# A hybrid trunk kernel: token-shift share, softmax maximum, two inverse levels and norm scaling on ScalarE, S5 back-rotation sums as TensorE products

## Chip, cores and metric

The kernel runs on one core of one Trainium2 chip. The metric is the device time of one launch in microseconds, the median of several runs. Everything is float32.

## What is computed

Two residual layers over 256 tokens of width 1024. Each layer normalises its input, projects it once, and feeds four mixers of width 256: SSD (Mamba-2, chunks of 128), dilated softmax attention with normalised q and k, RWKV-7 and S5. The four outputs, three of them RMS-normalised and RWKV's by groups, are concatenated, projected and added. Layer 0 then has a dense SwiGLU of width 2816, layer 1 eight experts of that width, two per token. The parts that the change touches, cut from the reference:

```python
# RWKV-7: token shift, unit norm of the keys, group norm
prev = jnp.pad(pf, ((0, 0), (1, 0), (0, 0)))[:, :-1]
pf = pf + mu * (prev - pf)
...
kk = kk * lax.rsqrt(jnp.sum(kk * kk, axis=-1, keepdims=True) + 1e-12)
...
y = (y - mean) * lax.rsqrt(var + RWKV_GN_EPS)
# softmax of one branch
row_max = jnp.max(scores, axis=-1)
probs = jnp.exp(scores - row_max[..., None])
# S5: output of the complex state h
y = (jnp.einsum('gcp,sbgp->bsgc', c_re, h_re)
     - jnp.einsum('gcp,sbgp->bsgc', c_im, h_im))
# all RMS norms
y = xf * lax.rsqrt(jnp.mean(xf * xf, axis=-1, keepdims=True) + eps)
```

The RWKV recurrence is done by chunks of 128 tokens, each of which needs the inverse of a unit triangular 128 x 128 matrix per head.

## The kernel before

**Form.** The program is written by engine: a list of instructions for each of SyncE (weight reads), TensorE, ScalarE, GpSimd and VectorE, in program order, tied by semaphores called flags. `need(engine, flag, layer, i)` waits for the i-th event of a layer. `do(ins, flag)` issues an instruction and makes its own engine wait for its end, so an engine never overlaps two of its instructions; without a flag it counts on the engine's own chain. Nothing is planned by a tool: the order in each engine's list is written by hand in the layer loops at the end of each engine's block. A product lands in one of eight PSUM banks, used in the fixed rotation of `TILE_ORDER`; `acquire` waits until the bank's last reader (`READER`) has signalled, `has` waits until a tile is filled.

**Stages.** Per layer: norm and transposes; projections `fm(q)` (256 features x 256 tokens, 16 products of 128 x 256) with ScalarE copying each bank to SBUF; the mixers, interleaved; the output projection into four banks that stay taken; second norm; then the dense layer or the experts. Weights stream through a ring of eleven 512 KB slots, each refilled once its last product has run. Layer 0 has extra work: VectorE builds S5's rotation tables before the mixers and the attention's distance masks between them (`distance_masks`); for layer 1 GpSimd builds the tables at the end of layer 0's mixer.

**Token shift** (`rwkv_mix`, L1770 on): ScalarE has copied the bank into `rk`, one column to the right; VectorE subtracts neighbours for two tiles (L1772), then multiplies by mu and adds, tile by tile (L1774).

**S5.** Bank `bu` holds B u of a group pair j (0 to 7), real and imaginary. VectorE multiplies it by the tables `e_re`, `e_im` (L1992, L1993), GpSimd adds the four parts into `z5` (L1657, L1658), VectorE scans (L2010) and multiplies the result by the tables again (`s5_rotate_back`, same lines), GpSimd adds or subtracts them once more (L1665, L1666, flag `s5_h`), and TensorE multiplies by the padded C (`s5_output`, L968, 32 output rows per pair, two products per pair). The scratch `p5` holds two pairs, so VectorE's pair j waits for GpSimd's pair j-2. VectorE then adds the skip term (L2024).

**The inverse** (`rwkv_level`, `rwkv_x`, `rwkv_t`, `masked_level`): seven levels l, block size 2^l. GpSimd masks the off-diagonal blocks (L1641, seven per chunk), TensorE multiplies them by T transposed (tile X, L874), ScalarE copies X (L1395), TensorE forms the two updates (tiles TT at L884 and T at L889), VectorE adds them to `tt_` and `tm_` (L1902, L1905). The last level updates only `tt_`. Chunk 0's levels lie between the other mixers' work, chunk 1's in the second half.

**Norms.** TensorE or an accumulating Square sums squares; VectorE scales the sum by 1/n and adds eps (L1808 keys, L1947 q and k, L2034 S5, L1874 SSD, L1983 attention, L1922 group norm); ScalarE does Ln and Exp(-0.5 x) (L1358, L1359). In layer order the first chunk's levels on VectorE are followed by the small dt operations (`dt_rest`, L1832 to L1839), the squares of q and k (L1942) and SSD's inputs; ScalarE's list there is: copy X of level 5, logarithm for dt (L1466), copy of the q/k projection (L1380), copy X of level 6, and so on.

**Softmax** (`att_maximum`): VectorE reduces the row maximum (L1967) and subtracts it from the scores (L1968; 512 columns for the first token tile, 1024 for the second); ScalarE takes one Exp per token tile (L1482, L1485); VectorE multiplies by the pattern count (L1976), sums and divides.

## Time and profile before

| | |
|---|---|
| median of 3 runs | 1505.9 us (1505.44 to 1507.41) |
| the profiled execution | 1508.38 us |
| its span (first to last instruction) | 1506.7 us |
| TensorE busy | 1419.7 us (94%) |
| VectorE busy | 445.7 us (30%), 849 instructions |
| ScalarE busy | 187.0 us (12%), 410 instructions |
| GpSimd busy | 159.7 us (11%), 232 instructions |
| mean granted TensorE clock | 0.979 of 2.4 GHz |
| mixer of layer 0, dense layer | some 17 to 246 us, 246 to 487 us |
| mixer of layer 1, router and experts | some 487 to 709 us, 709 us to the end |

A busy share over the whole span says little here, since two thirds of it are matrix products. The chain of work leads back from the last instruction to what released each step; the busy table by stretch and the timelines of single engines show how full each engine is in the mixers. In timelines, a bracket holds the idle time before the instruction and what ended it; consecutive instructions of one line are merged with their count and summed length. Engine names in rows: PE TensorE, DVE VectorE, ACT ScalarE, POOL GpSimd.

### The profile page before, as it was taken

The numbers are of one execution on the slowest core, as the hardware profiler recorded it, in microseconds if no ns is written. First come the engines' busy times: TensorE is split into PE (matmuls) and PEld (weight loads), VectorE is DVE, ScalarE is ACT, GpSimd is POOL, SyncE is SP. The second block draws the span as 40 slices with busy tenths as digits, with TensorE's granted clock in tenths as the row PEclk, the third lists the DMA queues.
The fourth block names the chain that finished last, engine by engine and source line by source line (L and its number), as shares of the span: only waits on it lengthen the run. The fifth ranks groups of instructions, "written<-read, shape, count | busy, mean of one in ns | idle before, by whom it ended". The sixth has DMA issues, their size and how long they took to land.

```text
span 1506.7 us, 28763 instructions
## 1 busy us (share of the span) xinstructions
PE 1419.7 (94%) x12594; PEld 792.7 (53%) x12594; DVE 445.7 (30%) x849; ACT 187.0 (12%) x410; POOL 159.7 (11%) x232
## 2 busy tenths in 40 slices
PE   7878889999999998879899999999999999999998
PEld 6757764444444875765445345453453544535444
DVE  6998764000001388683210100200102001010010
ACT  2222221000001041321010000000000000000000
POOL 3432245000000215220000000000000000000000
PEclk9989999999999999999799999999999999999999
DMA  7311012544443331002399999999999999999996
GB/s 269 121 47 57 29 43 98 179 148 146 152 154 140 114 113 57 29 28 84 115 350 387 353 385 337 364 383 347 383 349 344 392 351 367 354 357 397 344 363 243
DMA packets 95730, 349.18 MB, mean 232 GB/s; under 512 B 10864, under 2 KB 10864, under 8 KB 95600
## 3 DMA queue, kind: packets, MB, share of 16 engines
q1 hardware_dynamic: 95600, 347.29, 62.2%
q8 instruction: 101, 1.65, 0.4%
q14 instruction: 29, 0.24, 0.0%
HBM read 346.20 MB, written 1.05 MB: 230 GB/s over the span
## 4 chain that ended last, share of the span: by engine, by line
PE 79%; DVE 17%; issue 2%; POOL 1%; ACT 1%; DMA 1%; DVEq 0%; SPq 0%; ACTq 0%; POOLq 0%
PE ps L1159 30%; PE ps L1197 15%; PE ps L1042 9%; PE ps L1065 5%; PE ps L737 3%; PE ps L1130 2%; PE ps L996 2%; PE ps L1118 2%; DVE arena L2010 1%; PE ps L1174 1%; DVE arena L1992 1%; PE ps L1026 1%; DVE arena L1993 1%; DVE arena L1889 1%; PE ps L884 1%
## 5 line engine op out<-in xcount | busy, mean ns | idle before, releaser
L1159 PE MATMUL ps<-ring,arena 128*32 128x512 f32 (+1 forms) x4608 | 463.7, 557 | 1.0 <-DVE arena L2226 0.7
L1159 PEld LDWEIGHTS ps<-ring,arena 128*32 128x32 f32 x4608 | 149.4, 110 | 299.2 <-issue 293.3
L1197 PE MATMUL ps<-ring,arena 128*32 128x256 f32 x4224 | 232.5, 379 | 0.0
L1197 PEld LDWEIGHTS ps<-ring,arena 128*32 128x32 f32 x4224 | 136.6, 110 | 91.8 <-issue 4.8
L2213 DVE TENSOR_TENSOR arena<-arena,ps 128x256 f32<-128x256 f32 (+1 forms) x72 | 27.8, 398 | 525.6 <-ACT arena L1537 525.6
L1042 PE MATMUL ps<-ring,arena 128*128 128x512 f32 x320 | 140.8, 593 | 2.8 <-DVE arena L2049 2.8
L737 PE MATMUL ps<-arena,ring 128*128 128x256 f32 x512 | 115.3, 385 | 0.0
L737 PEld LDWEIGHTS ps<-arena,ring 128*128 128x128 f32 x512 | 98.0, 193 | 17.5 <-issue 3.1
L1042 PEld LDWEIGHTS ps<-ring,arena 128*128 128x128 f32 x320 | 59.9, 190 | 75.2 <-issue 75.2
L1065 PE MATMUL ps<-ring,arena 128*128 128x512 f32 x176 | 77.2, 592 | 0.0
L2049 DVE TENSOR_TENSOR arena<-arena,ps 128x256 f32<-128x256 f32 x22 | 8.3, 417 | 202.1 <-ACT arena L1519 202.1
L1537 ACT ACTIVATE arena<-ps 128x256 f32<-128x256 f32 (+1 forms) x72 | 25.4, 366 | 264.0 <-PE ps L1159 263.9
L1531 ACT COPY arena<-ps 128x512 f32<-128x512 f32 (+2 forms) x48 | 19.4, 455 | 298.5 <-PE ps L1174 298.5
L1065 PEld LDWEIGHTS ps<-ring,arena 128*128 128x128 f32 x176 | 33.4, 190 | 41.6 <-issue 41.6
L1641 POOL TENSOR_TENSOR xh<-arena,lvl 128x512 f32<-128x512 f32 x28 | 38.9, 1389 | 109.0 <-ACT arena L1395 82.2
L996 PE MATMUL ps<-ring,arena 128*128 128x512 f32 x96 | 43.5, 596 | 3.3 <-DVE arena L1870 3.3
L884 PE MATMUL ps<-arena 128*128 128x128 f32 x192 | 29.9, 305 | 11.8 <-issue 10.7
L1130 PE MATMUL ps<-arena,xh 128*128 128x96 f32 x256 | 33.7, 295 | 2.1 <-DVE arena L2195 2.1
L884 PEld LDWEIGHTS ps<-arena 128*128 128x128 f32 x192 | 26.4, 211 | 16.4 <-issue 12.9
L874 PE MATMUL ps<-arena,xh 128*128 128x128 f32 x192 | 29.2, 300 | 5.7 <-DVE arena L1902 4.6
L1130 PEld LDWEIGHTS ps<-arena,xh 128*128 128x128 f32 x256 | 32.4, 209 | 2.7 <-DVE arena L2195 2.2
L874 PEld LDWEIGHTS ps<-arena,xh 128*128 128x128 f32 x192 | 26.4, 208 | 13.7 <-issue 12.1
(368 smaller groups left out, 1242.2 us busy)
## 6 DMA issues: line engine op xcount, KB each, us to landing
ring<-in_gu_moe SPq DMA_DIRECT2D x352, 512.0 KB, 6.7
ring<-in_d_moe SPq DMA_DIRECT2D x176, 512.0 KB, 7.2
ring<-in_mix_w SPq DMA_DIRECT2D x60, 516.0 KB, 4.4
ring<-in_gu_dense SPq DMA_DIRECT2D x44, 512.0 KB, 3.5
ring<-in_d_dense SPq DMA_DIRECT2D x22, 512.0 KB, 3.5
sw<-in_small_w SPq DMA_DIRECT2D x2, 928.0 KB, 10.1
x<-in_x SPq DMA_DIRECT2D x2, 512.0 KB, 4.7
out_x<-x SPq DMA_DIRECT2D x4, 256.0 KB, 3.2
```

The lines of the kernel that those rows point to most:

```text
L737: ins = mm(t[:, i * T:(i + 1) * T], w[:, k * P:(k + 1) * P], hT[:, k, :], start=(k == 0), stop=(k == KT - 1))
L874: ins = mm(t[:, h * P:(h + 1) * P], noff[:, l % 2, h, :], tt_[:, h, :] if l else ident[:], start=True, stop=True)
L884: ins = mm(t[:, h * P:(h + 1) * P], tm_[:, h, :], xs_[:, h, :], start=True, stop=True)
L996: ins = mm(ts[q], mixT[:, k, (q // 2) * P:(q // 2 + 1) * P], w[:, (q % 2) * 512:(q % 2) * 512 + 512], start=(k == WO_ORDER[0]), stop=False)
L1042: ins = mm(ps[:, DENSE_GU[b], :], hT[:, k, b * P:(b + 1) * P], w[:, kk_, :], start=(k == 0), stop=(k == KT - 1))
L1065: ins = mm(ps[:, DENSE_Y[2 * b + hf], :], avT[:, c % 3, b, f, :], w[:, hf * 512:(hf + 1) * 512], start=(c == 0 and f == 0), stop=(c == NC_ ...
L1118: ins = mm(ps[:, b, at:at + 256], GT[rows, tt, g, :], ys[rows, g, :], start=(g == 0), stop=(g == 2))
L1130: ins = mm(ps[:, r, i * CAP:(i + 1) * CAP], xh[:, tt, k * P:(k + 1) * P], G[:, tt, :], start=(tt == 0), stop=(tt == TT - 1))
L1159: ins = mm(o, xgT[:, k, cols(g)], m, start=(k == 0), stop=(k == KT - 1))
L1197: ins = mm(ps[cols(j), 4 + g, 0:256], stationary(q, u, g), w[:, 256 * j:256 * j + 256], start=(u == 0), stop=(u == D_UNITS - 1))
L1641: do(pool.tensor_tensor(noff[:, l % 2], nm, bc(lvl[:, l, :], [P, H, P], 1), ALU.mult), rk_off)
L2213: tt_op(av3[:, r, 0:n], sil3[:, r, 0:n], ps[:, r, n:2 * n], ALU.mult).then_inc(prod_ready.sem, 1)
```

## The change

1. *Token shift*: ScalarE writes (1 - mu) times the bank into `pf`, two instructions per projection with a per-partition scale, ahead of its copy; VectorE adds mu times the shifted tile in one instruction per tile. The subtraction goes. The table 1 - mu is built once at the start.
2. *Norm scaling*: `rsqrt` gives 1/n and eps to the Ln itself and reads the sum where it lies (banks for keys, S5, q and k). The seven VectorE operations and their flags go. q and k are two Ln/Exp pairs instead of one. ScalarE's first exponential waits for the eps constants.
3. *Softmax*: VectorE negates the maximum (4 columns) instead of subtracting it; ScalarE's Exp takes it as a bias, one instruction per head.
4. *Levels 5 and 6*: ScalarE copies the off-diagonal blocks straight from the banks into `tt_` and `tm_`, 32 or 64 partitions at a time; VectorE has no part in them.
5. *S5*: GpSimd's sums after the back-rotation go; TensorE does four products per pair with C real, C imaginary twice and minus C real. VectorE's first product goes to `p5b`, which now holds four pairs, the second back into `z5`. Pair 4 waits until TensorE has read the first four (`s5_read`). GpSimd's first two masks move ahead in its list, as it has nothing left between them.

The diff, cut to its core:

```diff
 def s5_output(layer, t, js):
-    for i, c in enumerate((cpad_re, cpad_im)):
+    for i in range(4):
         for j in js:
-            need(pe, s5_h, layer, j + 1)
+            need(pe, s5_back, layer, j + 1)
+            c, p = ((c_re, p5b[:, j % 4, 0, :]), (c_im, p5b[:, j % 4, 1, :]),
+                    (c_im, z5[:, j, 0, :]), (c_nre, z5[:, j, 1, :]))[i]
             r = slice(32 * (j % 4), 32 * (j % 4) + 32)
-            ins = mm(t[r, ...], c[:, j, :], z5[:, j, i, :], start=(i == 0), stop=(i == 1))
+            ins = mm(t[r, ...], c[:, j, :], p, start=(i == 0), stop=(i == 3))
+        if i == 1 and 7 not in js:
+            ins.then_inc(s5_read.sem, 1)
...
 def s5_rotate_back(layer, js):
     for j in js:
         if j == 0:
             need(dve, s5_z, layer, 8)
-        if j >= 2:
-            need(dve, s5_h, layer, j - 1)
-        s5_products(j, z5[:, j], s5_back)
+        if j == 4:
+            need(dve, s5_read, layer, 1)
+        do(tt_op(p5b[:, j % 4], z5[:, j], bc(e_re[:, j, :], [P, 2, T], 1), ALU.mult))
+        do(tt_op(z5[:, j], z5[:, j], bc(e_im[:, j, :], [P, 2, T], 1), ALU.mult), s5_back)
...
 (GpSimd)
-    for j in range(8):
-        need(pool, s5_back, layer, j + 1)
-        b = j % 2
-        do(pool.tensor_tensor(z5[:, j, 0, :], p5[:, b, 0, 0, :], p5[:, b, 1, 1, :], ALU.subtract))
-        do(pool.tensor_tensor(z5[:, j, 1, :], p5[:, b, 1, 0, :], p5[:, b, 0, 1, :], ALU.add), s5_h)
-        if j == 1:
-            masked_level(layer, 0, 0)
-            masked_level(layer, 0, 1)
+    masked_level(layer, 0, 0)
+    masked_level(layer, 0, 1)
...
 (ScalarE)
-def rsqrt(src, dst, f=None):
-    do(A(dst, src, ACT.Ln))
+def rsqrt(src, dst, n, eps, f=None, read=None):
+    do(A(dst, src, ACT.Ln, scale=1.0 / n, bias=eps), read)
     do(A(dst, dst, ACT.Exp, scale=-0.5), f)
...
+    for i in range(2 if q < 4 else 0):
+        do(A(pf[:, 2 * q + i, :], t[:, i * T:(i + 1) * T], ACT.Identity, scale=omu[:, layer, 2 * q + i:2 * q + i + 1]))
     do(act.copy(dst, v3(t, 2)), fm_out)
...
+def rwkv_merge(layer, c, l):
+    h = 2 ** l
+    t = v3(has(act, layer, ("TT", c, l)), H)
+    for r in range(0, P, 2 * h):
+        a = slice(r, r + h), slice(None), slice(r + h, r + 2 * h)
+        do(act.copy(tt_[a], t[a]), rk_ttm if r + 2 * h == P else None)
+    if l < 6:
+        t = v3(has(act, layer, ("T", c, l)), H)
+        for r in range(0, P, 2 * h):
+            a = slice(r + h, r + 2 * h), slice(None), slice(r, r + h)
+            do(act.copy(tm_[a], t[a]), rk_tm if r + 2 * h == P else None)
...
     rwkv_x(layer, 0, 5)
+    rwkv_merge(layer, 0, 5)
     need(act, dt_c, layer, 1)
     do(A(dtl, dtu, ACT.Ln), dt_d)
     evac_fm(layer, 8)
     rwkv_x(layer, 0, 6)
     bank_copy(layer, "xt", xs, ssd_xs, m=2)
+    rwkv_merge(layer, 0, 6)
...
-    do(A(a0, a0, ACT.Exp), att_e)
+    for h in range(H):
+        do(A(a0[:, h, :], a0[:, h, :], ACT.Exp, bias=amx[:, 0 * H + h:0 * H + h + 1]),
+           att_e if h == H - 1 else None)
...
     bank_copy(layer, "P1", pt1, att_pt, m=4)
     bank_copy(layer, "P2", pt2, att_pt, m=4)
+    rwkv_merge(layer, 1, 5)
     rwkv_x(layer, 1, 6)
     (squares of "ya")
+    rwkv_merge(layer, 1, 6)
...
 (VectorE)
 def rwkv_mix(layer, q):
-    do(tt_op(pf[:, m, :], rk[:, m, 0:T], rk[:, m, 1:1 + T], ALU.subtract))
     for i in (2 * q, 2 * q + 1):
-        do(stt(pf[:, i, :], pf[:, i, :], pp(layer, "mu", i, 1), rk[:, i, 1:1 + T], ALU.mult, ALU.add),
+        do(stt(pf[:, i, :], rk[:, i, 0:T], pp(layer, "mu", i, 1), pf[:, i, :], ALU.mult, ALU.add),
...
     do(dve.tensor_reduce(mx, a, AX.X, ALU.max))
-    do(tt_op(a, a, bc(mx, [P, H, n], 2), ALU.subtract), att_m)
+    do(ts(mx, mx, -1.0, None, ALU.mult), att_m)
...
-                rwkv_level(layer, 0, 5)
                 dt_rest(layer)
                 att_squares(layer)
-                rwkv_level(layer, 0, 6)
                 ssd_x(layer)
-                att_sums(layer)
...
                 rwkv_level(layer, 1, 4)
-                rwkv_level(layer, 1, 5)
-                rwkv_level(layer, 1, 6)
```

## Rows read from the trace of the kernel before

**Rows 1.** The page: the chain that ended last, by engine.

```profile
PE 79%; DVE 17%; issue 2%; POOL 1%; ACT 1%; DMA 1%; DVEq 0%; SPq 0%; ACTq 0%; POOLq 0%
```

**Rows 2.** Busy time by stretch: PE, PEld, DVE, ACT, POOL, granted clock, DMA.

```profile
96.00:119.00 23.00, 15.66 (x78) 9.49 (x77) 19.50 (x26) 2.62 (x4) 18.27 (x19) 0.78 0.00 1
...
246.00:487.00 241.00, 236.42 (x599) 107.04 (x597) 18.69 (x39) 21.14 (x47) 2.06 (x3) 1.00 0.45 149
...
562.00:588.00 26.00, 19.48 (x99) 12.64 (x99) 22.41 (x31) 2.62 (x4) 19.48 (x20) 0.87 0.00 0
...
636.00:674.00 38.00, 29.05 (x191) 23.20 (x187) 35.47 (x57) 6.45 (x15) 10.61 (x7) 0.96 0.09 28
674.00:709.00 35.00, 34.54 (x167) 22.30 (x168) 11.16 (x24) 6.70 (x20) 0.00 (x0) 1.00 0.19 60
```

**Rows 3.** Timeline of VectorE, layer 0: start, length, line, tiles, idle before.

```profile
46.09 0.69 DVE L1772 TENSOR_TENSOR arena<-arena 128x512 f32<-128x512 f32 x1
...
74.78 0.69 DVE L1808 TENSOR_SCALAR arena<-ps 128x512 f32<-128x512 f32 x1
```

**Rows 4.** Timelines of ScalarE, one stretch in each layer.

```profile
140.27 0.42 ACT L1358 ACTIVATE arena<-arena 128x256 f32<-128x256 f32 x1 [0.28 <-DVE arena L2034]
...
537.54 1.99 ACT L1416 ACTIVATE arena<-ps,par 128x256 f32<-128x256 f32 x4 [5.92 <-PE ps L773]
...
621.23 0.21 ACT L1466 ACTIVATE st<-st 128x8 f32<-128x8 f32 x1 [9.11 <-DVE st L1832]
...
622.09 0.58 ACT L1395 COPY arena<-ps 128x512 f32<-128x512 f32 x1
...
626.62 0.37 ACT L1384 COPY arena<-ps 128x256 f32<-128x256 f32 x1 [3.32 <-PE ps L903]
```

**Rows 5.** The chain of work in order of time, layer 1: q/k projection on TensorE.

```profile
611.44 6.91 PE ps L737 x32
```

**Rows 6.** Timeline of VectorE, layer 1, S5 back-rotation.

```profile
562.19 0.69 DVE L1992 TENSOR_TENSOR arena<-arena,e_re 128x512 f32<-128x512 f32 x1
...
564.36 1.10 DVE L1993 TENSOR_TENSOR arena<-arena,e_im 128x512 f32<-128x512 f32 x1
...
569.16 1.74 DVE L1992 TENSOR_TENSOR arena<-arena,e_re 128x512 f32<-128x512 f32 x1
...
579.81 1.25 DVE L1992 TENSOR_TENSOR arena<-arena,e_re 128x512 f32<-128x512 f32 x1 [0.69 <-POOL arena L1666]
...
587.45 0.99 DVE L2024 SCALAR_TENSOR_TENSOR arena<-arena,par,ps 128x256 f32<-128x256 f32 x2 [1.93 <-PE ps L968]
```

**Rows 7.** Timeline of GpSimd, layer 1: two level masks.

```profile
567.74 2.62 POOL L1641 TENSOR_TENSOR xh<-arena,lvl 128x512 f32<-128x512 f32 x2
```

**Rows 8.** Timeline of TensorE, layer 1: last S5 products, next level.

```profile
586.29 1.05 PE L968 MATMUL ps<-arena 128*32 128x256 f32 x6 [0.98 <-POOL arena L1666]
587.68 1.13 PE L874 MATMUL ps<-arena,xh 128*128 128x128 f32 x8 [0.34 <-issue]
```

**Rows 9.** Timelines of VectorE and TensorE, layer 0, around level 5.

```profile
155.80 0.69 DVE L1902 TENSOR_TENSOR arena<-ps,arena 128x512 f32<-128x512 f32 x1
...
160.81 1.88 PE L823 MATMUL ps<-arena,blk 128*128 128x512 f32 x4
```

**Rows 10.** Timeline of VectorE, layer 0, second half of the mixer.

```profile
180.18 0.66 DVE L1922 TENSOR_SCALAR st<-st 128x4 f32<-128x4 f32 x1
...
185.84 0.69 DVE L1968 TENSOR_TENSOR arena<-arena,st 128x512 f32<-128x512 f32 x1
...
194.10 1.22 DVE L1968 TENSOR_TENSOR arena<-arena,st 128x1024 f32<-128x1024 f32 x1
...
198.62 1.76 DVE L1976 TENSOR_TENSOR arena<-arena,cnt 128x512 f32<-128x512 f32 x1
...
204.32 0.74 DVE L1877 TENSOR_SCALAR arena<-arena,st 128x256 f32<-128x256 f32 x2 [0.64 <-ACT st L1359]
```

**Rows 11.** Timeline of TensorE, layer 0, end of the mixer.

```profile
236.26 0.44 PE L943 MATMUL ps<-ident,arena 128*128 128x128 f32 x2 [1.71 <-DVE arena L1928]
```

More of the change, by code:

```diff
@@ L281, in trunk @@
         rgate, rsel, rpos = (v3(rtab[:, 18 * i:18 * i + 18], 2) for i in range(3))
+        omu = sb("omu", [P, DEPTH, 8])
+        eps_ = sb("eps_", [P, 3])
+        eps_norm, eps_unit, eps_group = (eps_[:, i:i + 1] for i in range(3))
         st_at = [0]
@@ L1429, in _ @@
                 do(A(dec, dec, ACT.Exp), rk_exp)
-                need(act, rk_ss, layer, 1)
-                rsqrt(rsq, rsq, rk_rs)
+                rsqrt(v3(has(act, layer, "kks"), 2), rsq, 1, eps_unit, rk_rs, rk_ss)
                 evac_fm(layer, 5)
@@ L1456, in _ @@
                 act.preload_act_table_set(LN_EXP)
-                need(act, s5_ss, layer, 1)
-                rsqrt(y5[:, 0, :], y5[:, 0, :], s5_rs)
+                rsqrt(has(act, layer, "o5", 0, 256), y5[:, 0, :], GW, eps_norm, s5_rs, s5_ss)
                 rwkv_x(layer, 0, 4)
@@ L1805, in rwkv_keys @@
                 do(stt(kp, kp, 1.0, pf[:, 2:4, :], ALU.add, ALU.mult))
-                t = has(dve, layer, "kks")
-                do(ts(rsq, v3(t, 2), 1e-12, None, ALU.add), rk_ss)
+                has(dve, layer, "kks")
                 for m in range(2):
@@ L2030, in s5_gate @@
                 do(tt_op(q5, g5, g5, ALU.mult), s5_sq)
-            def s5_sums(layer):
-                t = has(dve, layer, "o5", 0, 256)
-                do(ts(y5[:, 0, :], t, 1.0 / GW, EPS, ALU.mult, ALU.add), s5_ss)
             def s5_out(layer):
@@ L2099, in _ @@
                 rwkv_level(layer, 0, 3)
-                s5_sums(layer)
                 dt_first(layer)
```

109 lines of the change are left out of this document (52 added, 57 removed).

## The prediction, made before any run of the changed kernel

> **What bounds the kernel now.** I read the page's chain of work first: TensorE carries 79% of it, VectorE 17% [rows 1]. Cut by stage, the busy table shows where those 17% lie [rows 2]. From 246 to 487 us (dense layer) TensorE is busy 236.4 of 241 us at clock 1.00, and the expert stage after 709 us looks the same; nothing of the change is in either. In the two mixer stages (17 to 246 us, 487 to 709 us) VectorE is full: 19.5 of 23 us in 96:119, 22.4 of 26 in 562:588, 35.5 of 38 in 636:674, with TensorE at 68 to 76%. So VectorE's work, and the round trips it shares with GpSimd and ScalarE, set the mixer's end, except from 674 to 709 us, where TensorE is busy 34.5 of 35 us, and in the first projections of layer 1. Whatever ends a mixer earlier moves the dense or expert stage as a whole: the weight reads that open it wait for the same slots that the mixer releases.
>
> **Token shift, layer 0.** Four subtractions of 0.69 us, with their gap 0.72 us each, leave VectorE [rows 3]. It is behind here (it has just built tables), so 4 x 0.72 = 2.9 us are gained by 68 us. GpSimd's pair sums stand between, but each starts on VectorE's own product, so its short waits shift with it. ScalarE pays eight products with a per-partition scale; the nearest row is 0.50 us each (1.99 us for four) [rows 4]. It copied those banks long before VectorE came; only when the cover is gone, for the fourth pair in layer 1, do 1.0 us stand against 0.72 saved, and there the next projection on TensorE hides both (the same form took 6.9 us) [rows 5]. So layer 1: 0.
>
> **Unit-norm constant.** One bank read of 0.69 us (0.72 with its gap) leaves VectorE in both layers [rows 3]: 0.7 us each, as VectorE runs without a pause behind it. ScalarE's logarithm reads the bank instead, at its old place behind the decay exponentials, and its result is still there before VectorE has done the first four scans.
>
> **S5 back-rotation.** VectorE keeps its 16 products. GpSimd loses 16 operations per layer. That removes three things. First, VectorE's wait of 0.69 us [rows 6]. Secondly, collisions: a product with both operands in SBUF takes 0.69 us, but 1.10 us when a GpSimd operation starts beside it and 1.74 us beside the two level masks (2.62 us) [rows 6, 7]; the excess over 562 to 584 us adds up to 4.5 us. Thirdly, the tail: after the last product GpSimd needs two more pairs, and TensorE's products run until 587.3 us [rows 7, 8]. What comes late next is TensorE, with four products per group instead of two, in four column strips that overlap: three products in two rounds took 1.05 us, about 0.43 us a round [rows 8].
> Laid out for layer 1, from VectorE's first product (562.19, now 561.47 for the constant): four products 2.9 us, the masked matrices 3.7 us (eight of 0.46), four products 2.9 + 0.5 us (the masks still collide), level 0 1.4 us, eight products 5.8 + 1.2 us (levels 2 and 3 of the masks now fall here) end at 579.9 us. TensorE's level-1 products (2 us, behind the rounds of the fifth and sixth group) end about 580.3. The new wait, the fifth group for TensorE's first two rounds, ends one microsecond after the fourth group, while level 0 takes 1.4 us: no cost. Behind it stands only VectorE's own chain. Then four rounds (1.8 us): TensorE's next level starts at 582.1 instead of 587.68, VectorE's skip sum at 582.2 instead of 587.45 [rows 6, 8]. Without the 0.7 of the constant this is 4.9 us on TensorE's path (layer 1, where a projection follows) and 4.6 us on VectorE's (layer 0, where two halves of convolution and the masks of distances follow). Bounds: if the level-1 products and these rounds, 3 to 4 us in all, run at the lower of the two clock levels, as much of 96:119 must have with its mean of 0.78 [rows 2], up to 3 us less; if collisions vanish wholly, 1.5 more. I take 4.9 and 4.6.
>
> **S5 norm scaling.** ScalarE no longer waits 0.28 us for VectorE's scaling [rows 4], and the level copy queued behind it starts that much earlier: 0.3 us per layer.
>
> **Levels 5 and 6, first chunk.** VectorE loses three additions of 0.69 us; ScalarE gains four pieces of 32 partitions x 128 and one of 64 x 256. The one of 256 columns costs what the copy of 256 columns does, 0.37 us; that copy is also the bound of the others from above, and 0.21 us, for 8 columns, the one from below [rows 4]. I take 0.30 us with its gap, the middle between the two rows. Two pieces (0.6) stand where one addition (0.7) stood. ScalarE now waits for the level-5 product, which TensorE does behind the q/k projection [rows 5]; queued behind that wait are the softplus logarithm, the q/k copy and the level-6 copy, for which VectorE's squares and TensorE's level-6 product wait. Before, the logarithm started at 621.23, behind VectorE's level 5 [rows 4], and TensorE's products were done at 620.1; four pieces, two of them beside the second product, let it start at 620.9: 0.35 us in layer 1. In layer 0 VectorE comes late to level 5, at 155.80, as it builds distance masks until then, and the sums of squares start at 160.81, 5.0 us later [rows 9]. With level 5 off its queue, the small dt operations and the squares follow at once: 0.2 + 0.3 (logarithm) + 0.6 (copy) + 0.6 (level-6 copy) + 0.9 us (TensorE): 2.65 us. So 2.35 us.
>
> The Trainium skill, page "ScalarE: Activation LUTs", section on rules for kernel authors, says to put additions and multiplications on VectorE. By it these moves would lengthen the path. Here the rows differ: from a bank, ScalarE's 512 columns take 0.58 us against VectorE's 0.69.
>
> **Second half, VectorE-bound from 172.8 to 210 and 635.8 to 673 us.** Subtractions of the maximum, 0.69 and 1.23 us (0.72 and 1.26 with gaps), become 4-column operations of 0.2 us: 0.5 + 1.05. The SSD norm's scaling (two columns, some 0.2 us) and the idle 0.64 us behind it go: 0.8. The group-norm scaling showed 0.66 us, most of it a collision that the next operation will inherit: 0.2 [rows 10]. Sum 2.55 us per layer. ScalarE's exponentials grow from one to four pieces: at most 0.50 us each (256 columns with a bias) [rows 4], 1 to 1.4 us more per tile, hidden since VectorE first does some 12 us of other work (the subtraction at 185.84, the use at 198.62) [rows 10]. The second chunk's levels 5 and 6 and the attention norm lie in the TensorE-bound stretch: 0.
>
> **Tail, layer 0.** TensorE waits 1.71 us for the scaled group [rows 11]; the scaling in front goes. It is the kind that showed 0.66 us in the other chunk [rows 10]; as GpSimd is busy with tables here, I take 0.45. In layer 1 TensorE arrives last: 0.
>
> **Start.** Three fills and one product stand before the first exponential, some 0.7 us, ending before the first sum of squares: 0.
>
> **Sum.** Layer 0: 2.9 + 0.7 + 4.6 + 0.3 + 2.35 + 2.55 + 0.45 = 13.85. Layer 1: 0.7 + 4.9 + 0.3 + 0.35 + 2.55 = 8.8. Together 22.65 us. The profiled span of 1506.7 us becomes 1484.0; that execution took 1508.4, 2.5 us above the median of 1505.9, so the median becomes 1483.2 us.
>
> **Rivals.**
> (a) *New work on TensorE and ScalarE comes late.* Low clock in both S5 stretches (2 x 3 us), pieces at 0.58 us, as a 512-column copy, instead of 0.30 (eight in the first chunks, 2.2 us), and an ignored collision or two: 9 us less, 1492. For it: clocks of 0.78 and 0.87 in these very windows [rows 2]. Against it: TensorE then idles less. Chance 0.2.
> (b) *The clock pays extra.* The idle gaps before the half-clock products close; if half of what 96:119 and 562:588 lack (0.22 x 23 and 0.13 x 26 us) and two similar dips return, 6 us more: 1477. Chance 0.17.
> (c) *The gain is hidden*: the change leaves VectorE's list in another order and waits for TensorE swallow it. 1504 to 1507. Against it: VectorE is at 85 to 93% in these windows. Chance 0.03.
> (d) *Slower, by the clock.* If the earlier dense stage began at a lower granted level and held a mean under 0.91 instead of 1.00, its 236.4 us of TensorE would take 23 us longer and cancel everything; at 0.90 it would be 26 us, 1509 (from 0.90 down it shows as slower). Nothing in the trace shows a dip there. Chance 0.03.
> (e) *It doesn't do what it says*: the extra waits order ScalarE ahead of what TensorE needs in the second chunk, and 674 to 709 us stretches by 10 us: 1493. Chance 0.02.
>
> **How the numbers follow.** The forecast, 1483.2, has 0.55. The range holds it, (a) nearly whole and (b): 1476 to 1492. About 0.2% (3 us) is what a measurement can tell from no change. Faster by more than that: forecast, (a), (b), (e) = 0.94; within: 0.03; slower: 0.03.
>
> **What the next profile would show.** Right: skip sum 20.5 to 21 us after the first back-rotation product (25.3 now); no GpSimd operation beyond seven masks per chunk; sums of squares 2.5 to 3 us after the masks of distances end; VectorE's second half 2.5 us shorter per layer; dense stage starting 13 to 14 us earlier, experts 22 to 23 us. Wrong: TensorE rounds of 0.85 us, pieces near 0.6 us, or VectorE waits for a bank in 172 to 210 us.

## The result, and the profile after

| | before | after |
|---|---|---|
| median of the runs, us | 1506.3 (1505.4 to 1507.4, 4 runs) | 1494.1 (1492.7 to 1494.8, 4 runs) |
| profiled execution, us (its span) | 1508.4 (1506.7) | 1493.9 (1491.1) |

The ratio is 0.9917, with a 95% interval of 0.9902 to 0.9931: 12.2 us faster. The forecast was 22.65 us and 1483.2 us, so the direction is right, the size is not, and the time lies 2 us above the range. The page of the changed kernel, its busy lines and the chain's shares:

```profile
PE 1412.7 (95%) x12658; PEld 785.5 (53%) x12658; DVE 419.1 (28%) x817; ACT 206.0 (14%) x462; POOL 130.5 (9%) x202
...
PE 83%; DVE 14%; issue 2%; ACT 1%; POOL 0%; DMA 0%; DVEq 0%; ACTq 0%; POOLq 0%
```

VectorE's share of the chain fell from 17 to 14% [rows 1]. Laid beside the trace of before, the same instructions come earlier by these amounts (before minus after, from the span's start; "step alone" is the gain since the row above, and layer 1's first row counts from layer 0's last):

| event | layer 0, us | step alone | forecast | layer 1, us | step alone | forecast |
|---|---|---|---|---|---|---|
| first back-rotation product | 93.22 to 88.86: 4.36 | 4.4 | 3.6 | 562.19 to 551.87: 10.32 | 0.6 | 0.7 |
| skip sum | 118.55 to 111.38: 7.17 | 2.8 | 4.6 | 587.45 to 577.23: 10.22 | -0.1 | 4.9 |
| addition of level 4 | 143.09 to 136.66: 6.43 | -0.7 | 0.3 | 609.48 to 598.66: 10.82 | 0.6 | 0.3 |
| products of the second chunk | 171.47 to 164.47: 7.00 | 0.6 | 2.35 | 634.47 to 623.16: 11.31 | 0.5 | 0.35 |
| TensorE's level-5 product of the second chunk, behind VectorE's level 4 | 210.65 to 201.27: 9.38 | 2.4 | 2.55 | 674.05 to 659.97: 14.08 | 2.8 | 2.55 |
| last transposition of y | 236.26 to 226.56: 9.70 | 0.3 | 0.45 | 697.88 to 683.63: 14.25 | 0.2 | 0 |

The dense stage starts 9.7 us earlier and is as long as before. After layer 1's mixer another 1.4 us come, which the forecast doesn't have; this stretch took 808.8 us before and 806.8 to 808.3 in four profiles of the changed kernel, so whether they belong to the change is open. The span is 15.6 us shorter. So 7.05 of the missing 10.4 us are in the span; 1.2 us lie around it (2.8 us now, 1.7 before), and 2.2 us are the choice of the execution that was profiled: that of before was 2.05 us above the median of its four runs, that of after 0.15 us below.

The large misses are in rows 2 to 4 of this table. First the S5 stage. VectorE, layer 1, timeline (start, length, tiles, idle before):

```profile
558.44 1.44 DVE L2031 TENSOR_TENSOR arena<-arena,e_re 128x512 f32<-128x512 f32 x1
...
564.26 1.64 DVE L2032 TENSOR_TENSOR arena<-arena,e_im 128x512 f32<-128x512 f32 x1
565.93 1.80 DVE L2031 TENSOR_TENSOR arena<-arena,e_re 128x512 f32<-128x512 f32 x1
567.77 0.69 DVE L2032 TENSOR_TENSOR arena<-arena,e_im 128x512 f32<-128x512 f32 x1
...
574.25 0.69 DVE L1926 TENSOR_TENSOR arena<-ps,arena 128x512 f32<-128x512 f32 x1 [2.89 <-PE ps L896]
575.37 0.69 DVE L1928 TENSOR_TENSOR arena<-ps,arena 128x512 f32<-128x512 f32 x1 [0.42 <-PE ps L901]
577.23 1.00 DVE L2037 SCALAR_TENSOR_TENSOR arena<-arena,par,ps 128x256 f32<-128x256 f32 x2 [1.17 <-PE ps L983]
```

and TensorE, both layers (the last products of the fifth and sixth group, level 1, the last four rounds):

```profile
105.52 1.91 PE L983 MATMUL ps<-arena 128*32 128x256 f32 x14 [1.94 <-DVE arena L2032]
107.36 1.16 PE L896 MATMUL ps<-arena 128*128 128x128 f32 x8
...
568.52 3.62 PE L983 MATMUL ps<-arena 128*32 128x256 f32 x14 [1.94 <-DVE arena L2032]
572.07 2.08 PE L896 MATMUL ps<-arena 128*128 128x128 f32 x8
...
575.19 1.92 PE L983 MATMUL ps<-arena 128*32 128x256 f32 x16
```

Three things are to be seen. Three of the sixteen products take longer than 0.69 us: 1.44 us beside the masks of levels 0 and 1, 1.64 and 1.80 us beside those of levels 2 and 3. VectorE, which in [rows 6] waited for GpSimd, now waits for TensorE: for level 1 and for the last rounds. And the same instructions, after the same gap of 1.94 us, take 1.91 us in layer 0 and 3.62 in layer 1. The windows give the granted clock (columns as in [rows 2]):

```profile
88.00:112.00 24.00, 18.49 (x131) 12.56 (x131) 21.41 (x32) 2.62 (x4) 5.50 (x4) 1.00 0.00 1
...
563.00:578.00 15.00, 12.21 (x78) 7.53 (x71) 10.21 (x13) 1.87 (x2) 2.97 (x2) 0.77 0.00 1
...
570.00:572.00 2.00, 2.00 (x10) 0.54 (x4) 1.33 (x2) 0.00 (x0) 0.00 (x0) 0.50 0.00 0
```

The last line is the lower of the two levels, 1.2 GHz; in layer 0 it is 2.4 throughout.

From the first back-rotation product to the skip sum it is 22.5 us in layer 0 and 25.4 in layer 1 (25.3 in both before; forecast 20.5 to 21).

Secondly layer 0 around levels 5 and 6. ScalarE (the softplus logarithm L1497, the q/k copy L1398, the copy of X of level 6 L1413):

```profile
147.41 0.55 ACT L1426 COPY arena<-ps 32x128 f32<-32x128 f32 x2 [0.35 <-PE ps L901]
149.63 0.21 ACT L1497 ACTIVATE st<-st 128x8 f32<-128x8 f32 x1 [1.67 <-DVE st L1858]
149.87 0.58 ACT L1398 COPY arena<-ps 128x512 f32<-128x512 f32 x1
150.49 0.58 ACT L1413 COPY arena<-ps 128x512 f32<-128x512 f32 x1
```

and TensorE, from the sums of the squared S5 output (L1003) to those of the q/k squares (L833):

```profile
131.21 2.05 PE L1003 MATMUL ps<-arena,ones 128*128 128x256 f32 x4 [3.17 <-DVE arena L2043]
133.04 1.60 PE L885 MATMUL ps<-arena,xh 128*128 128x128 f32 x8
...
147.20 1.13 PE L885 MATMUL ps<-arena,xh 128*128 128x128 f32 x8
148.17 0.60 PE L732 MATMUL ps<-ident,arena 128*128 128x128 f32 x4
151.17 1.99 PE L896 MATMUL ps<-arena 128*128 128x128 f32 x8 [2.40 <-issue]
152.95 2.73 PE L833 MATMUL ps<-arena,blk 128*128 128x512 f32 x4
```

The pieces of level 5 (0.55 us for two, forecast 0.60) are done by 148.0, and TensorE has X of level 6 at 148.3. But ScalarE's copy of it stands behind a logarithm whose input comes when VectorE's distance masks end (149.36), so TensorE idles 2.40 us. Then L896 takes 1.99 us and L833 2.73 us, against 1.13 and 1.88 in layer 1. Before the change the level-6 product took 1.91 us at this place, too, and only the sums ran in 1.88 [rows 9]; the line is the last one below.

L1003 took 1.10 us before the change and 2.05 now. The lower level was there before as well, but one wait earlier, on the two products of level 3 (granted clock 0.83 in 132:142). TensorE, layer 0, before:

```profile
133.28 1.95 PE L884 MATMUL ps<-arena 128*128 128x128 f32 x8 [0.78 <-issue]
135.02 1.92 PE L889 MATMUL ps<-arena 128*128 128x128 f32 x8
...
159.06 1.91 PE L884 MATMUL ps<-arena 128*128 128x128 f32 x8
```

On level 3 it cost nothing that can be seen: TensorE waited for the squared S5 output afterwards in any case, 1.54 us instead of the 3.17 us of now.

### The profile page after: what moved, and what is told of

Read it like the earlier page. It is cut to its first block, busy times and chain, and to the rows that moved or that the text cites. A ratio compares the mean times of both kernels' runs of the same rounds, so it can differ in the third digit from the quotient of the medians.

```text
span 1491.1 us, 28844 instructions
## 1 busy us (share of the span) xinstructions
PE 1412.7 (95%) x12658; PEld 785.5 (53%) x12658; DVE 419.1 (28%) x817; ACT 206.0 (14%) x462; POOL 130.5 (9%) x202
## 3 DMA queue, kind: packets, MB, share of 16 engines
HBM read 346.20 MB, written 1.05 MB: 233 GB/s over the span
## 4 chain that ended last, share of the span: by engine, by line
PE 83%; DVE 14%; issue 2%; ACT 1%; POOL 0%; DMA 0%; DVEq 0%; ACTq 0%; POOLq 0%
PE ps L1175 31%; PE ps L1213 15%; PE ps L1058 9%; PE ps L1081 5%; PE ps L747 3%; PE ps L1012 3%; PE ps L1146 2%; PE ps L1134 2%; DVE arena L2021 2%; PE ps L896 1%; PE ps L1190 1%; PE ps L885 1%; PE ps L1042 1%; DVE arena L1913 1%; PE ps L732 1%
## 5 line engine op out<-in xcount | busy, mean ns | idle before, releaser
L1572 ACT ACTIVATE arena<-ps 128x256 f32<-128x256 f32 (+1 forms) x72 | 25.3, 365 | 263.0 <-PE ps L1175 263.0
L1012 PE MATMUL ps<-ring,arena 128*128 128x512 f32 x96 | 43.5, 596 | 3.7 <-DVE arena L1896 3.7
L896 PE MATMUL ps<-arena 128*128 128x128 f32 x192 | 28.6, 295 | 12.8 <-issue 12.8
L896 PEld LDWEIGHTS ps<-arena 128*128 128x128 f32 x192 | 25.1, 202 | 17.2 <-issue 15.4
L2213 DVE TENSOR_TENSOR x<-x,ps 128x512 f32<-128x512 f32 x36 | 22.4, 682 | 34.9 <-PE ps L1134 34.9
## 6 DMA issues: line engine op xcount, KB each, us to landing
sw<-in_small_w SPq DMA_DIRECT2D x2, 928.0 KB, 10.4
```

What stands on the lines that cost most here:

```text
L896: ins = mm(t[:, h * P:(h + 1) * P], tm_[:, h, :], xs_[:, h, :], start=True, stop=True)
L1012: ins = mm(ts[q], mixT[:, k, (q // 2) * P:(q // 2 + 1) * P], w[:, (q % 2) * 512:(q % 2) * 512 + 512], start=(k == WO_ORDER[0]), stop=False)
```

## The experiments

The theories: **collisions** with the two masks, **TensorE's order** (four rounds of the fifth and sixth group in front of level 1), **ScalarE's order** in layer 0, and **TensorE's clock**. The rival of the first two is that the doubled number of products costs the gain by itself, that of the third that VectorE's total work sets the end of the chunk. All kernels are the changed one with one edit, except dist_late (two) and the last two (three and four). Stage lengths are from their profiles; ratios are against the kernel before (after: 0.9917). Below, "S5 stage" is first back-rotation product to skip sum, and "chunk" is skip sum to the end of the second chunk's products in layer 0 (111.38 to 167.28 us after the change, 55.9 us).

**Parts undone.** The S5 part:

```diff
-                do(tt_op(z5[:, j], z5[:, j], bc(e_im[:, j, :], [P, 2, T], 1), ALU.mult), s5_back)
+                do(tt_op(p5[:, b, 1], src, bc(e_im[:, j, :], [P, 2, T], 1), ALU.mult), f)
...
+                do(pool.tensor_tensor(z5[:, j, 0, :], p5[:, b, 0, 0, :], p5[:, b, 1, 1, :], ALU.subtract))
+                do(pool.tensor_tensor(z5[:, j, 1, :], p5[:, b, 1, 0, :], p5[:, b, 0, 1, :], ALU.add), s5_h)
...
```

> The changed kernel with its S5 back-rotation undone: GpSimd forms the sums again and TensorE has two products per pair. The prediction priced this part at 9.5 us (4.9 + 4.6), so by it this kernel is at 1494.1 + 9.5 = 1503.6 us. The trace of the changed kernel says less: from the first back-rotation product to the skip sum it took 22.5 us in layer 0 (25.3 before) and 25.4 in layer 1 (25.3 before), so the part is worth 2.8 us in layer 0 and nothing in layer 1: 1497 us, with a mixer of layer 1 as long as in the changed kernel.

Measured: 1496.3 us, ratio 0.9922 (0.9904 to 0.9940); S5 stage 25.4 and 25.3 us. So the part was worth 2.9 us in layer 0 of the first profile and nothing in layer 1, and the time says the same within its interval; 9.5 was the largest wrong term of the sum. This kernel has low-clock products in the stage too (L895, level 1, below), and so had the kernel before (mean clock 0.87 in layer 1, [rows 2]). Yet with GpSimd's sums in the path the stage took 25.3 to 25.4 us in all four cases, wherever the low clock lay:

```profile
108.99 1.92 PE L980 MATMUL ps<-arena 128*32 128x256 f32 x6 [0.73 <-POOL arena L1698]
110.83 2.08 PE L895 MATMUL ps<-arena 128*128 128x128 f32 x8
```

Levels 5 and 6 back on VectorE:

```diff
-                rwkv_merge(layer, 0, 5)
...
+                rwkv_level(layer, 0, 5)
                 dt_rest(layer)
                 att_squares(layer)
+                rwkv_level(layer, 0, 6)
...
```

> The changed kernel with levels 5 and 6 back on VectorE as whole additions (both chunks). The prediction priced their move at 2.35 us in layer 0 and 0.35 in layer 1: 1496.8 us. The trace of the changed kernel says less: between the level-4 addition and the products of the second chunk it won 0.6 us in layer 0 and 0.5 in layer 1, so 1495.2 us. In layer 0 the rival reason is that ScalarE's copy of X of level 6 stands behind its logarithm of the softplus, and that waits for the distance masks: by it the sums of squares start 3.6 us or a little more after the masks end whoever adds the levels.

Measured: 1495.4 us, ratio 0.9928 (0.9903 to 0.9952). Skip sum to the sums of squares is 0.7 us longer in layer 0 and 0.4 in layer 1, as the trace said. At the products of the second chunk 0.5 us are left in layer 1 and nothing in layer 0, where the sums ran 1.94 us here and 2.73 in the changed kernel (2.6 to 3.2 in its other three profiles).

Token shift and softmax maximum, each undone:

```diff
-                    do(A(pf[:, 2 * q + i, :], t[:, i * T:(i + 1) * T], ACT.Identity, scale=omu[:, layer, 2 * q + i:2 * q + i + 1]))
...
+                do(tt_op(pf[:, m, :], rk[:, m, 0:T], rk[:, m, 1:1 + T], ALU.subtract))
...
-                do(ts(mx, mx, -1.0, None, ALU.mult), att_m)
+                do(tt_op(a, a, bc(mx, [P, H, n], 2), ALU.subtract), att_m)
...
```

> The changed kernel with the token shift back on VectorE alone (a subtraction per pair, no product on ScalarE). The prediction priced it at 2.9 us in layer 0 and nothing in layer 1. By it the first back-rotation product of layer 0 starts at 91.8 instead of 88.9 us, layer 1 is unchanged, and the time is 1497.0 us. Rival (the price is hidden behind the table work of GpSimd and TensorE's projections): under 1 us, 1495 us.

> The changed kernel with the softmax maximum subtracted by VectorE again and one exponential per tile. The prediction priced this part of the second half at 0.5 + 1.05 = 1.55 us per layer, as VectorE is full there: 3.1 us in all, 1497.2 us, with the stretch from the second chunk's products to the transposition of its output 1.5 us longer in each layer. Rival (the exponentials in four pieces cost ScalarE what VectorE saves, and VectorE waits for them): no change, 1494 us.

Measured: 1496.8 us (ratio 0.9939) and 1495.5 us (0.9920). Without ScalarE's share of the token shift the first back-rotation product of layer 0 starts at 92.75 us, against 88.9 to 89.8 in the four profiles of the changed kernel: 3.0 to 3.9 us, forecast 2.9. In layer 1 it is nothing, as forecast: 325.2 us from layer 0's last transposition to layer 1's first product, against 325.3. With the old softmax the stretch from the start of the second chunk's products to the last transposition is 63.8 and 62.1 us against 62.1 and 60.5: 1.7 us in each layer, forecast 1.55. The intervals of all four kernels with a part undone overlap that of the changed kernel, so what each part is worth is read from the stages and not from the times. In the prediction a rule of the Trainium skill, page "ScalarE: Activation LUTs", section "Rules for kernel authors", spoke against putting such work on ScalarE; in neither case here, float32 tiles in a stage that VectorE bounds, did it lengthen the path.

**Collisions.**

```diff
+                if l == 2 and not c:
+                    need(pool, s5_back, layer, 8)
                 do(pool.tensor_tensor(noff[:, l % 2], nm, bc(lvl[:, l, :], [P, H, P], 1), ALU.mult), rk_off)
```

> The changed kernel with GpSimd's masks of levels 2 and 3 in the first chunk held back until VectorE's last back-rotation product. Today they stand beside two of these products, which take 1.64 and 1.80 us instead of 0.69 in both layers. Collision theory: 2.0 us per layer go, first product to skip sum takes 20.5 us in layer 0, and in layer 1 at least 2 us less than 25.4: 1490 us; if the shorter gap also keeps TensorE's clock up in layer 1, 20.5 us there too and 1487 us. Rival: the collisions only move, to the level-1 additions (0.69 us each) on VectorE: half of it or less, 1493 us.

Measured: 1488.8 us, ratio 0.9872 (0.9844 to 0.9900); S5 stage 20.5 and 20.5 us. VectorE's timeline, layer 1, and GpSimd's two masks there:

```profile
563.78 0.69 DVE L2033 TENSOR_TENSOR arena<-arena,e_re 128x512 f32<-128x512 f32 x1
564.50 0.69 DVE L2034 TENSOR_TENSOR arena<-arena,e_im 128x512 f32<-128x512 f32 x1
565.23 0.69 DVE L2033 TENSOR_TENSOR arena<-arena,e_re 128x512 f32<-128x512 f32 x1
...
569.81 0.69 DVE L1928 TENSOR_TENSOR arena<-ps,arena 128x512 f32<-128x512 f32 x1 [0.26 <-PE ps L896]
...
569.72 2.62 POOL L1678 TENSOR_TENSOR xh<-arena,lvl 128x512 f32<-128x512 f32 x2 [10.15 <-DVE arena L2034]
```

The products that took 1.64 and 1.80 us take 0.69 us. The masks now run beside the additions of level 1 (569.81 us and the next), which have one operand in a bank and take 0.69 us as before. 2.05 us are gained in layer 0: the whole excess of (1.64 - 0.69) + (1.80 - 0.69). So the collisions do not move. Later in layer 0, 1.4 us of this are lost: there eight products of the output projection (L1012) took 5.37 us instead of 3.67, at a granted clock of 0.83 in 180:190, and VectorE waited 1.53 us for the level behind them. best_a and best_b, with the same late masks, don't show that. GpSimd's two masks in the changed kernel (layer 0) show how they work:

```profile
100.64 1.71 POOL L1676 TENSOR_TENSOR xh<-arena,lvl 128x512 f32<-128x512 f32 x1 [4.32 <-DVE arena L1923]
102.93 1.26 POOL L1676 TENSOR_TENSOR xh<-arena,lvl 128x512 f32<-128x512 f32 x1 [0.57 <-ACT arena L1413]
```

They end at 102.35 and 104.19; VectorE's products, begun at 101.26 and 102.94, end at 102.90 and 104.74, each 0.55 us after the mask. This is what the Trainium skill, page "SBUF — State Buffer", section "SBUF: two separate sides", states: a VectorE operation with two inputs in SBUF and a GpSimd operation that reads SBUF hold the shared ports in turn, the later one blocked for the whole of the other.

**TensorE's order and number.**

```diff
+                rwkv_t(layer, 0, 1)
                 s5_output(layer, y5_tile, range(4, 6))
-                rwkv_t(layer, 0, 1)
```

> The changed kernel with TensorE's level-1 products (2 us) in front of the products of the fifth and sixth group instead of behind them. Their operands are ready in the gap in which TensorE waits for the sixth group. Queue theory: VectorE's wait for level 1 goes (0.26 + 0.20 us in layer 0) and the last four rounds start when the last group is ready: about 1 us less to the skip sum in layer 0 (21.5 instead of 22.5). Clock theory: as the products fill the gap, layer 1 keeps clock 1.00 and goes from 25.4 to 21.5 as well, 3.9 us. Together 4.9: 1489.2 us. Without the clock theory the waits of 2.89 and 0.42 us in layer 1 shrink by at most 2: 1491 us.

Measured: 1490.1 us, ratio 0.9886 (0.9857 to 0.9915); S5 stage 21.6 and 21.4 us. TensorE, layer 1:

```profile
566.53 1.13 PE L896 MATMUL ps<-arena 128*128 128x128 f32 x8 [0.78 <-issue]
567.50 1.06 PE L901 MATMUL ps<-arena 128*128 128x128 f32 x8
568.49 2.59 PE L983 MATMUL ps<-arena 128*32 128x256 f32 x18
571.91 1.91 PE L983 MATMUL ps<-arena 128*32 128x256 f32 x14 [0.83 <-DVE arena L2032]
```

Level 1 now fills the gap, and the stage is 0.9 us shorter in layer 0. Layer 1 is 1.1 us below the 22.5 us that it takes where the lower level doesn't fall on it (below). The time alone doesn't tell this kernel from the changed one: the intervals overlap, as do those of the next experiment and of the two under ScalarE's order.

```diff
-                for i in range(4):
+                for i in range(2):
...
```

> The changed kernel with half of the back-rotation products on TensorE left out (the two that read the scan's rotated-in-place halves are missing, so the S5 output lacks those terms; VectorE still forms them): two rounds per group instead of four, as before the change. If the doubled number of TensorE products itself costs the gain, the skip sum comes 2 us earlier in layer 0 (1 us each before level 1 and behind it) and 2 to 4 us earlier in layer 1: 1488 to 1490 us. If the masks that collide with VectorE's products and the clock cost it, it is 1 us in layer 0 and 0 to 1 in layer 1, where the idle gap gets longer and the clock stays low: 1492 to 1493 us.

Measured: 1491.4 us, ratio 0.9893 (0.9873 to 0.9914); S5 stage 20.8 and 23.4 us, granted clock 0.77 in 563:578 of layer 1. Layer 0 wins 1.7 us, nearer to the 2 us of the first reading than to the one microsecond of the second: the four rounds do cost, in front of level 1 and at the end. The second part the prediction had in its sum (1.8 us for four rounds), the first it had not; order gets 0.9 us back without leaving a product out. The number of products isn't the whole, as the late masks gain 2.05 us with all of them.

**The clock.**

```diff
                         ins = mm(t[r, (j // 4) * T:(j // 4 + 1) * T], c[:, j, :], p, start=(i == 0), stop=(i == 3))
+                        if i == 0 and j == 4:
+                            for _ in range(4):
+                                mm(t[64:96, T:2 * T], c_re[:, 6, :], z5[:, 0, 0, :], start=True, stop=True)
```

> The changed kernel with four extra products into a free strip of the S5 bank, in the gap of 1.94 us in which TensorE waits for the sixth group (568.52 us in layer 1). Clock theory: TensorE fell to the lower of its two clock levels in layer 1 because of this gap, and its next products took 3.62 us instead of the 1.91 of layer 0; with the gap filled the clock stays at 1.00, first product to skip sum takes 22.5 us in layer 1 as in layer 0, 2.8 us less: 1491.3 us. Queue theory (four rounds ahead of the level-1 products set the end, whatever the clock): no gain, 1494, or some tenths more if a filler ends after the sixth group is ready.

Measured: 1490.4 us, ratio 0.9876 (0.9857 to 0.9895); S5 stage 22.4 and 22.4 us. Windows and TensorE's timeline, layer 1 (the extra products are L986):

```profile
563.00:578.00 15.00, 13.67 (x94) 9.39 (x90) 12.81 (x20) 4.37 (x5) 4.01 (x3) 1.00 0.00 1
```

```profile
565.79 1.67 PE L986 MATMUL ps<-arena 128*32 128x256 f32 x7
567.95 1.91 PE L983 MATMUL ps<-arena 128*32 128x256 f32 x14 [0.48 <-DVE arena L2035]
569.79 1.16 PE L896 MATMUL ps<-arena 128*128 128x128 f32 x8
```

That looks like the proof of the clock theory: 3.0 us less in layer 1. It is not one yet, since levels_old, too, had 22.5 us in layer 1, with the same gap of 1.94 us, and 24.2 in layer 0, where its instructions up to the skip sum are those of the changed kernel. So the changed kernel ran three more times with a profile, unaltered.

> The changed kernel again, unaltered, for a second profile. If the clock's fall is a fixed property of its gaps, first product to skip sum takes 22.5 us in layer 0 and 25.4 in layer 1, and the S5 sums of squares of layer 0 2.05 us, as in the first profile. If it lands at another place each time, at least one of the three profiles shows 22.5 us in layer 1 or more than 23.5 in layer 0.

> The changed kernel unaltered, third profile: expected as for the second.

> The changed kernel unaltered, fourth profile: expected as for the second.

Measured: 1496.1, 1492.4 and 1494.1 us.

| profile | S5 stage, layer 0 | S5 stage, layer 1 | S5 sums L1003, layer 0 | chunk |
|---|---|---|---|---|
| first | 22.5 | 25.4 | 2.05 | 55.9 |
| again1 | 24.1 | 25.4 | 2.04 | 56.0 |
| again2 | 22.4 | 22.5 | 1.33 | 57.2 |
| again3 | 22.5 | 22.5 | 1.86 | 56.1 |

TensorE in layer 1, again2:

```profile
570.63 1.91 PE L983 MATMUL ps<-arena 128*32 128x256 f32 x14 [1.93 <-DVE arena L2032]
572.47 1.16 PE L896 MATMUL ps<-arena 128*128 128x128 f32 x8
```

and in layer 0, again1:

```profile
106.43 3.47 PE L983 MATMUL ps<-arena 128*32 128x256 f32 x14 [1.95 <-DVE arena L2032]
109.83 1.16 PE L896 MATMUL ps<-arena 128*128 128x128 f32 x8
```

The same gap of 1.94 us ends at the upper or at the lower level from one execution to the next, in three of eight S5 stages at the lower, and then costs 1.6 to 2.9 us. In layer 0 the products behind the wait for the squared S5 output run at the lower level in all four. In again2 the fall comes a little later there and takes level 4 as well, for which VectorE waits, and the chunk is the longest:

```profile
135.68 2.05 PE L896 MATMUL ps<-arena 128*128 128x128 f32 x8 [0.78 <-issue]
```

All profiles with the same instructions in this stretch sort by the place of the fall. From the skip sum to the start of the second chunk's products in layer 0 it takes 51.9 to 52.1 us where level 3's products are the slow ones (s5_old, half, fill4), 53.1 to 53.3 where the S5 sums and the products of level 4's tile X are (first, again1, again3, shift_old, softmax_old, mask_late), and 54.4 where level 4's two updates are slow, too (again2, order).

The Trainium skill, page "TensorE: Matmul & The Clock Gate", Part 1, says of the rise to the upper level at the start of a kernel that its point varies from run to run of the same kernel. Here the fall within the kernel varies in the same way.

So fill4's profile shows only that its two S5 stages were undisturbed and that the fall behind them hit level 3. Its times say more: its four executions (1488.1 to 1490.5 us) lie below all seven of the changed kernel (1492.4 to 1496.1), and the intervals of the two ratios don't overlap. The extra products do gain; in which stages, one profile can't tell.

**ScalarE's order.** In front of the logarithm:

```diff
+                evac_fm(layer, 8)
                 rwkv_merge(layer, 0, 5)
+                rwkv_x(layer, 0, 6)
                 need(act, dt_c, layer, 1)
                 do(A(dtl, dtu, ACT.Ln), dt_d)
-                evac_fm(layer, 8)
-                rwkv_x(layer, 0, 6)
```

> The changed kernel with ScalarE's list in another order: the q/k copy, the pieces of level 5 and the copy of X of level 6 stand in front of the softplus logarithm, which waits for VectorE's distance masks in layer 0. If this queue is what kept levels 5 and 6 from paying (the theory), the level-6 products are done at about 150 us instead of 153.0, and the sums of squares start when VectorE's squares end, 152.1 us, at the upper clock (1.9 us instead of 2.73): 1.7 us earlier at the second chunk's products, 1492.4 us. If VectorE's masks alone set it, nothing changes there: 1494 us.

Measured: 1490.1 us, ratio 0.9893 (0.9870 to 0.9916); the chunk is 54.4 us, 1.5 less (the four profiles of the changed kernel have 55.9 to 57.2), half by the earlier start of the sums of squares and half by TensorE's level:

```profile
149.59 1.13 PE L896 MATMUL ps<-arena 128*128 128x128 f32 x8 [0.34 <-issue]
152.59 1.98 PE L833 MATMUL ps<-arena,blk 128*128 128x512 f32 x4 [1.86 <-DVE arena L1964]
```

In layer 1, where no masks stand in front of the dt operations, the new order makes the squares wait for the logarithm: skip sum to sums of squares takes 36.0 us instead of 35.3. The right place differs by layer. The time is 2.3 us below the forecast 1492.4, and this order need not be the reason: the S5 stage of layer 1, which the edit doesn't touch, took 21.8 us in this profile and 25.4 in the first one of the changed kernel. The lower level was in it here, too, but fell earlier, on the products of the first four groups (granted clock 0.72 in 560:566), and TensorE's wait for the sixth group went down from 1.94 to 0.40 us. So what the lower level costs hangs on where it falls.

The same order, and the distance masks late:

```diff
+                dt_rest(layer)
+                att_squares(layer)
+                ssd_x(layer)
                 if layer == 0:
                     distance_masks(1)
-                dt_rest(layer)
-                att_squares(layer)
-                ssd_x(layer)
```

> The same ScalarE order, and in layer 0 VectorE builds the distance masks (8.05 us) behind the dt operations, the squares and the product of xs with dt instead of in front, in the 4.0 and 3.9 us in which it waits for TensorE there. Theory: masks plus the queue behind them are what ends the first chunk in layer 0; the sums of squares then start when TensorE has done the q/k projection and level 6, about 149.8 us instead of 153.0, at the upper clock: 3.2 + 0.8 = 4.0 us earlier, 1490.1 us. Rival: VectorE's total work sets it, as the masks now lie in front of the score copies and hold the banks: 1494 us or more.

Measured: 1492.1 us, ratio 0.9909 (0.9884 to 0.9934). After the skip sum, the sums of squares start 0.9 us earlier than in x6_ahead, but the products end 54.4 us after the skip sum as there, and the transposition comes 113.9 us after it (x6_ahead: 113.8; changed kernel: 115.2). The rival holds: the masks now lie in front of the score copies, for which TensorE waits (0.58 us ahead of the second chunk's products). Moving the masks adds nothing to the order of ScalarE's list.

**All repairs together** (late masks, TensorE's order, ScalarE's order in layer 0 alone), and the same with extra products in the gap ahead of the S5 sums:

```diff
                 t = acquire(pe, layer, "o5")
+                for _ in range(6):
+                    mm(t[:, T:2 * T], ones[:], hT[:, 0, :], start=True, stop=True)
```

> Three repairs of the changed kernel together: level-1 products on TensorE in front of those of the fifth and sixth group, GpSimd's masks of levels 2 and 3 held back until the last back-rotation product, and in layer 0 ScalarE's q/k copy, level-5 pieces and level-6 copy in front of the softplus logarithm. If the causes are independent, first product to skip sum takes 19.5 us in both layers (20.5 with the late masks alone, 21.5 with the order alone), 3.0 us less in layer 0 and 5.9 in layer 1, and the logarithm's place 1.5 us more in layer 0: 10.4 us, 1483.7 us. If TensorE's clock falls elsewhere instead, as it did at level 4 of layer 0 with the late masks, 1.5 to 3 us of it are lost again: 1486 us.

> The same three repairs, and six extra products (2.6 us) into the unused half of the bank in the 3.2 us in which TensorE waits for the squared S5 output. Clock theory: in layer 0 that wait ended at the lower level, the sums took 2.05 us and the level-4 X 1.60 to 1.9 instead of 1.10 and 1.05, so 1.5 us are gained in layer 0 over the kernel without the extra products, and up to as much in layer 1 if its clock falls there too. Rival: the clock at this place isn't ruled by this gap: no difference, or some tenths lost.

Measured: 1484.9 us, ratio 0.9857 (0.9839 to 0.9874), S5 stage 19.5 and 20.6 us (best_a); and 1483.9 us, ratio 0.9841 (0.9827 to 0.9855), S5 stage 19.5 and 19.5 us (best_b). The layer 1 of best_a had a granted clock of 0.86 in 551:563, which is its missing microsecond. TensorE in layer 0, best_b (the extra products are L1002, the S5 sums L1005):

```profile
124.92 2.75 PE L1002 MATMUL ps<-arena,ones 128*128 128x256 f32 x12
128.18 1.13 PE L1005 MATMUL ps<-arena,ones 128*128 128x256 f32 x4 [0.50 <-DVE arena L2054]
129.15 1.05 PE L885 MATMUL ps<-arena,xh 128*128 128x128 f32 x8
...
148.13 3.49 PE L833 MATMUL ps<-arena,blk 128*128 128x512 f32 x4 [1.88 <-DVE arena L1975]
```

The S5 sums and level 4 are back at their lengths of the upper level, and skip sum to sums of squares is 1.2 us shorter than in best_a (39.7 against 40.9). But L833, behind a later wait, takes 3.49 us against best_a's 1.98, and that is more than the gain: the products end 54.8 us after the skip sum in best_b and 54.4 in best_a. Whether the one fall came in place of the other, one profile of each can't show. Between the two the intervals overlap, so what the extra products bring is open; that the repairs beat the changed kernel is shown.

## Why the prediction was wrong

**S5 back-rotation: the step that failed** (4.6 us forecast in layer 0 and 4.9 in layer 1; 2.8 and -0.1 came in the profile, 5.7 for both layers together in again2, where neither stage fell to the lower level). What goes, and that TensorE comes late next, was right. The layout behind it gave a stage of 20.7 us; it took 22.5 in layer 0, and four terms make up the difference:
- Collisions with the masks of levels 2 and 3: 1.2 us were put, 2.06 is the measured excess per layer. The row was there: a product beside the masks took 1.74 us [rows 6], and two of them would have made 2.1. The late masks show it.
- The collision with the first masks: 0.5 us put, 0.75 measured. No experiment takes it away.
- Level 1: I let it end some 0.4 us behind VectorE's last product. With both groups' four rounds in front it ended 1.1 us behind it in layer 0 (109.42 against 108.36). TensorE's order gets 0.9 us of it back.
- The last rounds: 1.9 us to the skip sum put, 2.0 measured.

With the late masks and TensorE's order the stage takes 19.5 us, which is the layout of 20.7 without its 1.2 us of collisions.

In layer 1 the clock comes on top, 2.8 us in the profile. I bounded it at 3 us less, as a range, and took none in the sum. With GpSimd's sums in the path the stage took 25.3 to 25.4 us with low-clock products in it; with them gone such products set its end if they fall behind the wait for the sixth group. Whether they do is luck: three of eight times. Rival (a) named this cause, though at both stages in every run, and its 1492 is 2 us below the time.

**S5 norm scaling** (0.3 us per layer): in layer 0 the step lost 0.7 us instead, as the lower level now falls on the S5 sums and the level-4 product (2.05 + 1.60 us against 1.10 + 1.05), for which ScalarE and VectorE wait, and no longer on level 3. In layer 1 0.6 us came.

**Levels 5 and 6, layer 0** (2.35 us, came 0.6). Behind the distance masks I put 2.65 us (the terms written there add up to 2.6) until the sums of squares, and it was 3.6. ScalarE's logarithm and copies took about what I put (1.8 us for 1.7); the missing 0.9 us are TensorE's level-6 product, put at 0.9 us and 1.8 measured, at the lower level behind an idle wait of 2.40 us. It had taken 1.91 us in the kernel before, too, and I put it at the upper level. The sums behind it ran 0.85 us longer, now also at the lower level. The queue on ScalarE was in the sum as a fixed price; that the level-6 copy needn't stand behind the masks I didn't ask, and moving it brings 1.5 us. In layer 1 0.5 us came, forecast 0.35.

**Near the forecast:** the unit-norm constant, the second half (2.4 and 2.8 for 2.55), the tail, no GpSimd operation beyond the seven masks, pieces at 0.27 us, a round at 0.48 us at the upper level (0.9 at the lower, in layer 1). **Token shift:** 2.9 forecast, 3.0 to 3.9 by undoing it.

**The other rivals.** (b), that the clock pays extra, didn't come: in the two S5 stages the low-clock products of the kernel before cost nothing (25.3 us in both), and no 6 us appear though the mean granted clock rose from 0.979 to 0.987. (c), that waits for TensorE swallow the gain, holds for layer 1's S5 stage and not for the sum. (d): the dense stage kept clock 1.00. (e): from the level-5 product to layer 1's last transposition it is 23.7 us, 23.8 before; nothing stretched.

**Between span and median** lie 3.4 us more. The sum took the gain from the median of before, which assumes that the profiled executions stand for their medians. The four profiles of one kernel here differ by 3.5 us in span (1489.9 to 1493.4), so a single profile is no firmer base than that. The range (1476 to 1492) gave room for the clock, but not for the clock, the collisions and this together.

## What to carry to other kernels

When the slowest partner of a stage is removed, price the stage anew from the next one's list: what stands in front of what on TensorE and ScalarE, and which waits have something ready queued behind them. A VectorE product with two operands in SBUF that met a GpSimd mask took longer by nearly the rest of that mask (0.95 and 1.11 us where 1.09 and 1.25 were left), and an addition with one operand in a bank didn't, so put GpSimd's work under VectorE's that reads a bank. Where TensorE waits several times within a stage that is on the path, treat its lower clock as a chance per execution, take several profiles before naming a cause, and try first to fill the gap with work that is due anyway.

## What was not expected of the hardware

The same instructions after the same gap ran at either clock level, from one execution of one kernel to the next (1.91 or 3.62 us for 14 records), with no difference in the code. And a product at the lower level costs nothing or nearly three microseconds by where it falls: on level 3 of layer 0 it hid in TensorE's next wait, one wait later it cost 1.2 us of the stretch, and in layer 1 behind the wait for the sixth group 2.8 us.
